# Sigmoids as tanh and the recurrence's factor from a root of a tanh, in a two-block float32 kernel

**Trace summary.** One profiled execution on the slowest core, in us unless ns is written; L12 is line 12 of the kernel. 1 busy time (PEld: TensorE's weight loads), 2 busy tenths in 40 slices (PEclk: granted clock), 3 DMA queues, 4 the chain that ended last, 5 costly groups with the idle time before them and its releaser, 6 DMA issues.

```text
span 1394.5 us, 15819 instructions
## 1 busy us (share of the span) xinstructions
PE 1347.8 (97%) x6078; PEld 1078.2 (77%) x6078; DVE 846.1 (61%) x1121; ACT 636.2 (46%) x891; POOL 73.9 (5%) x71
## 2 busy tenths in 40 slices
PE   5999999999999999999999998999999998999998
PEld 4887666688868888888888887887866776777886
DVE  6548356799966666666667333545267776644444
ACT  4333667433234443333434222512368888745232
POOL 4000000000000020000000000300002220000000
PEclk8999999999999999999999999999999999999999
DMA  6522000133222222322223222332231121223321
GB/s 197 180 91 91 31 31 31 61 106 136 91 91 91 91 91 92 112 98 90 90 92 116 94 90 90 115 128 91 65 117 61 61 76 61 91 80 132 107 75 60
DMA packets 98283, 128.74 MB, mean 92 GB/s; under 512 B 2952, under 2 KB 80688, under 8 KB 97712
## 3 DMA queue, kind: packets, MB, share of 16 engines
q1 hardware_dynamic: 97648, 127.71, 27.4%
q10 hardware_dynamic: 576, 0.22, 0.1%
HBM read 121.63 MB, written 6.29 MB: 92 GB/s over the span
## 4 chain that ended last, share of the span: by engine, by line
PE 78%; ACT 8%; DVE 8%; issue 3%; DMA 1%; ACTq 1%; SPq 0%; DVEq 0%
PE PS L1548 77%; ACT WH L549 2%; PE PS L1615 1%; DVE WL L946 1%; DVE SMALL L1396 1%; ACT S2A L774 1%; DMA STAGE<-in_w_in 1%; DVE CACC L1068 1%; DVE S2A L1391 1%; DMA ROWS<-in_lru_lambda 0%; ACT S2B L774 0%; DVE S2B L1391 0%; ACT PT L785 0%; DVE SPB L1133 0%; ACTq L507 0%
## 5 line engine op out<-in xcount | busy, mean ns | idle before, releaser
L549 ACT ACTIVATE WH<-STAGE 128x1024 fp32r<-128x1024 f32 x214 | 225.6, 1056 | 495.8 <-PE PS L1548 483.7
L946 DVE TENSOR_TENSOR WL<-STAGE,WH 128x1024 fp32r<-128x1024 f32 x214 | 275.2, 1288 | 233.1 <-ACT WH L549 232.8
L1548 PE MATMUL PS<-XH,WH 128*128 128x512 f32 x960 | 382.7, 399 | 1.1 <-DVE ATT L1101 0.8
L1548 PE MATMUL PS<-XH,WL 128*128 128x512 f32 x960 | 374.3, 390 | 0.0
L1548 PE MATMUL PS<-XL,WH 128*128 128x512 f32 x960 | 374.2, 390 | 0.0
L1548 PEld LDWEIGHTS PS<-XH,WH 128*128 128x128 f32 x960 | 180.5, 188 | 45.1 <-issue 5.0
L1548 PEld LDWEIGHTS PS<-XL,WH 128*128 128x128 f32 x960 | 180.6, 188 | 38.9 <-issue 2.7
L1548 PEld LDWEIGHTS PS<-XH,WL 128*128 128x128 f32 x960 | 180.4, 188 | 38.1
L1548 PE MATMUL PS<-WH,XH 128*128 128x512 f32 x224 | 88.3, 394 | 5.4 <-DVE WL L946 5.4
L1548 PE MATMUL PS<-WH,XL 128*128 128x512 f32 x224 | 87.9, 392 | 0.0
L1548 PE MATMUL PS<-WL,XH 128*128 128x512 f32 x224 | 87.9, 392 | 0.0
(11 more groups left out here) (287 smaller groups left out, 1931.2 us busy)
## 6 DMA issues: line engine op xcount, KB each, us to landing
STAGE<-in_w_in SPq DMA_DIRECT2D x52, 1024.0 KB, 5.0
STAGE<-in_w_up SPq DMA_DIRECT2D x22, 1024.0 KB, 5.1
STAGE<-in_w_down SPq DMA_DIRECT2D x11, 1024.0 KB, 4.9
STAGE<-in_w_out SPq DMA_DIRECT2D x4, 1024.0 KB, 4.9
STAGE<-in_w_rnn_out SPq DMA_DIRECT2D x4, 1024.0 KB, 5.0
STAGE<-in_w_attn_out SPq DMA_DIRECT2D x4, 1024.0 KB, 5.0
STAGE<-in_w_o SPq DMA_DIRECT2D x4, 1024.0 KB, 5.0
XTOK<-in_x SPq DMA_DIRECT2D x4, 512.0 KB, 5.5
```

The source lines that it names most:

```text
L549: act.activation(ring(WH, n), staged(n), ACT.Copy).then_inc(hi_done, 1)
L946: dve.tensor_tensor(ring(WL, n), staged(n), ring(WH, n).bitcast(F32), ALU.subtract)\
L1548: return pe.matmul(out_, lhsT, rhs, start=start, stop=stop, skip_group_check=True)
```

**Starting point.**

| what | value |
|---|---|
| median of three runs | 1396.41 us |
| profiled execution | 1396.26 us, span 1394.5 us |
| TensorE (PE) busy | 1347.8 us, 97% |
| VectorE (DVE) busy | 846.1 us, 61% |
| ScalarE (ACT) busy | 636.2 us, 46% |
| GpSimd (POOL) busy | 73.9 us, 5% |
| granted TensorE clock, mean | 0.989 |

**Computes.**

```python
def rg_lru(u, w_a, b_a, w_x, b_x, lam):
    r = jax.nn.sigmoid(block_diag_linear(u, w_a, b_a).astype(jnp.float32))
    i = jax.nn.sigmoid(block_diag_linear(u, w_x, b_x).astype(jnp.float32))
    log_a = -LRU_C * r * jax.nn.softplus(-lam.astype(jnp.float32))
    a = jnp.exp(log_a)
    b = jnp.sqrt(-jnp.expm1(2.0 * log_a)) * (i * u.astype(jnp.float32))
    ...                                   # h[t] = a[t] * h[t-1] + b[t]
def second_block(...):
...
        u = causal_depthwise_conv_2(u, conv_w[l], conv_b[l])
        y_rnn = rg_lru(u, ...) * jax.nn.silu(g_rnn)
        q = apply_partial_rope(q, cos, sin)
        k = apply_partial_rope(k, cos, sin)
        y_attn = sliding_window_attention_with_sinks(q, k, v, attn_sinks[l]) * jax.nn.silu(g_attn)
        merged = (jax.nn.sigmoid(m_rnn) * jnp.einsum("bsr,rd->bsd", y_rnn, w_rnn_out[l])
                  + jax.nn.sigmoid(m_attn) * jnp.einsum("bsa,ad->bsd", y_attn, w_attn_out[l]))
        x = x + jnp.einsum("bsd,de->bse", merged, w_o[l])
```

**Patch.** The sigmoid s(x) becomes (1 + tanh(x/2))/2. With t = tanh(x/2) for the recurrence's gate r, log a = -4 softplus(-lambda) (1 + t): the factor 1/2 and the one go into the scale and the bias of the exponential and of the tanh that follows it. The factor sqrt(1 - a^2) was the root of tanh(-log a) (1 + a^2); it becomes (1 + a) times the root of tanh(-log a / 2) / 4, whose halving supplies the 1/2 of the input gate's sigmoid. ScalarE's square (L830) and VectorE's product with it (L1426) go; VectorE gets a product (a + 1) x root ahead of the scan. For the input gate and the output gate, GpSimd's one product becomes a product and a sum, and the 1/2 of the output gate goes into the draining of its tile from PSUM. In the lists the exponential and the tanh move from unit 4m to unit 4m + 1, the roots from unit 4m + 1 to units 7, 11, 15 and 18, and the scans to units 8, 9, 12, 13, 16, 17, 19 and 20. The first tap no longer waits for the product with the square.

```diff
--- before.py
+++ after.py
@@ -289,9 +289,8 @@
         ya_silu = sem("ya_silu")
 
         uc_first, uc_ready, bd_done = sem("uc_first"), sem("uc_ready"), sem("bd_done")
-        gate_ri, tanh_ready, a_exp, a_sq = sem("gate_ri"), sem("tanh_ready"), sem("a_exp"), sem("a_sq")
-        bsq_ready, bsqrt, iu_ready, h_ready = (sem("bsq_ready"), sem("bsqrt"), sem("iu_ready"),
-                                               sem("h_ready"))
+        gate_ri, tanh_ready, a_exp = sem("gate_ri"), sem("tanh_ready"), sem("a_exp")
+        bsqrt, iu_ready, h_ready = sem("bsqrt"), sem("iu_ready"), sem("h_ready")
         yr_ready, yg_sig, yg_ready = sem("yr_ready"), sem("yg_sig"), sem("yg_ready")
 
         s2_rcp = sem("s2_rcp")
@@ -477,7 +476,11 @@
 
             def rec_input(c):
                 pool.wait_ge(gate_ri, 2 * c + 2)
-                pool.tensor_tensor(II[c % 4][:], II[c % 4][:], UC[c % 2][:], ALU.mult)\
+                nonlocal n
+                pool.tensor_tensor(II[c % 4][:], II[c % 4][:], UC[c % 2][:], ALU.mult).then_inc(gchain, 1)
+                n += 1
+                pool.wait_ge(gchain, n)
+                pool.tensor_tensor(II[c % 4][:], II[c % 4][:], UC[c % 2][:], ALU.add)\
                     .then_inc(iu_ready, 1)
 
             def rec_gated(c):
@@ -491,7 +494,10 @@
                 rec_input(2 * m - 1)
                 pool.wait_ge(yg_sig, 2 * m)
                 g = GT[:, 2 * ((m - 1) % 2):2 * ((m - 1) % 2) + 2, :]
-                pool.tensor_tensor(g, g, SIG[:], ALU.mult).then_inc(yg_ready, 1)
+                pool.tensor_tensor(SIG[:], SIG[:], g, ALU.mult).then_inc(gchain, 1)
+                n += 1
+                pool.wait_ge(gchain, n)
+                pool.tensor_tensor(g, g, SIG[:], ALU.add).then_inc(yg_ready, 1)
                 if m > 1:
                     rec_gated(2 * m - 3)
                 rec_gated(2 * m - 2)
@@ -745,8 +751,9 @@
             lam = SMALL[:, S_SP8:S_SP8 + KD]
             link(act.activation(lam, col(V_LAM, KD), ACT.Exp, scale=-1.0))
             link(act.activation(lam, lam, ACT.Ln, bias=1.0))
-            act.activation(SMALL[:, S_NSP8:S_NSP8 + KD], lam, ACT.Copy, scale=-LRU_C)
-            link(act.activation(lam, lam, ACT.Copy, scale=LRU_C))
+            act.activation(SMALL[:, S_NSP8:S_NSP8 + KD], lam, ACT.Copy, scale=-LRU_C / 2)
+            link(act.activation(lam, lam, ACT.Copy, scale=LRU_C / 4))
+            link(act.activation(col(V_BA, 2 * KD), col(V_BA, 2 * KD), ACT.Copy, scale=0.5))
 
             for i in range(12):
                 hi(U_G + i + 4)
@@ -799,7 +806,6 @@
                 act.wait_ge(drained, DR_GR + 4 * (c // 2) + c % 2 + 1)
                 if c >= 2:
                     act.wait_ge(iu_ready, c - 1)
-                    act.wait_ge(bsq_ready, c - 1)
                 act.activation(UC[c % 2][:], UP2[:, c % 2, 4:516], ACT.Identity,
                                scale=col(V_CW2 + 3 * KD + c), bias=col(V_CB2 + c))\
                    .then_inc(uc_first, 1)
@@ -811,27 +817,24 @@
                     act.wait_ge(x1_out, 16)
                 if c >= 4:
                     act.wait_ge(h_ready, c - 3)
-                act.activation(RR[c % 4][:], PS[:, 2, :], ACT.Sigmoid, bias=col(V_BA + c))\
+                act.activation(RR[c % 4][:], PS[:, 2, :], ACT.Tanh, scale=0.5, bias=col(V_BA + c))\
                    .then_inc(gate_ri, 1)
-                act.activation(II[c % 4][:], PS[:, 3, :], ACT.Sigmoid, bias=col(V_BX + c))\
+                act.activation(II[c % 4][:], PS[:, 3, :], ACT.Tanh, scale=0.5, bias=col(V_BX + c))\
                    .then_inc(gate_ri, 1)
 
             def rec_exp(c):
 
                 act.wait_ge(gate_ri, 2 * c + 2)
                 act.activation(YR[:, c, :], RR[c % 4][:], ACT.Exp,
-                               scale=SMALL[:, S_NSP8 + c:S_NSP8 + c + 1]).then_inc(a_exp, 1)
+                               scale=SMALL[:, S_NSP8 + c:S_NSP8 + c + 1],
+                               bias=SMALL[:, S_NSP8 + c:S_NSP8 + c + 1]).then_inc(a_exp, 1)
                 act.activation(RR[c % 4][:], RR[c % 4][:], ACT.Tanh,
-                               scale=SMALL[:, S_SP8 + c:S_SP8 + c + 1]).then_inc(tanh_ready, 1)
-
-            def rec_a_square(c):
-                act.wait_ge(a_exp, c + 1)
-                act.wait_ge(iu_ready, c + 1)
-                act.activation(UC[c % 2][:], YR[:, c, :], ACT.Square).then_inc(a_sq, 1)
+                               scale=SMALL[:, S_SP8 + c:S_SP8 + c + 1],
+                               bias=SMALL[:, S_SP8 + c:S_SP8 + c + 1]).then_inc(tanh_ready, 1)
 
             def rec_root(c):
-                act.wait_ge(bsq_ready, c + 1)
-                act.activation(RR[c % 4][:], RR[c % 4][:], ACT.Sqrt).then_inc(bsqrt, 1)
+                act.wait_ge(tanh_ready, c + 1)
+                act.activation(RR[c % 4][:], RR[c % 4][:], ACT.Sqrt, scale=0.25).then_inc(bsqrt, 1)
 
             def rnn_hi(ks):
 
@@ -877,12 +880,10 @@
                     first_tap(2 * m + 1)
                 if j % 2 == 0 and j < 32:
                     window_exp(j // 2)
-                if q == 0 and 0 < m <= KD // 2:
+                if q == 1 and 0 < m <= KD // 2:
                     rec_exp(2 * m - 2)
                     rec_exp(2 * m - 1)
-                    rec_a_square(2 * m - 2)
-                    rec_a_square(2 * m - 1)
-                if q == 1 and 0 < m <= KD // 2:
+                if j in (7, 11, 15, 18):
                     rec_root(2 * m - 2)
                     rec_root(2 * m - 1)
                 if q == 3 and j < 16:
@@ -891,7 +892,7 @@
                         act.wait_ge(drained, DR_GR + 4 * m + 2 + c % 2 + 1)
                         if m:
                             act.wait_ge(yg_ready, m)
-                        act.activation(SIG[:, c % 2, :], GT[:, c % 4, :], ACT.Sigmoid)\
+                        act.activation(SIG[:, c % 2, :], GT[:, c % 4, :], ACT.Tanh)\
                            .then_inc(yg_sig, 1)
                 if h >= 0 and h % 16 in (1, 3, 5, 7):
                     merge_gates(h)
@@ -1419,15 +1420,11 @@
                     else:
                         ins.then_inc(uc_ready, 1)
 
-            def rec_square(c):
-
-                dve.wait_ge(a_sq, c + 1)
-                dve.wait_ge(tanh_ready, c + 1)
-                dve.scalar_tensor_tensor(RR[c % 4][:], UC[c % 2][:], 1.0, RR[c % 4][:], ALU.add,
-                                         ALU.mult).then_inc(bsq_ready, 1)
-
             def rec_scan(c):
+                dve.wait_ge(a_exp, c + 1)
                 dve.wait_ge(bsqrt, c + 1)
+                link(dve.scalar_tensor_tensor(RR[c % 4][:], YR[:, c, :], 1.0, RR[c % 4][:], ALU.add,
+                                              ALU.mult))
                 dve.wait_ge(iu_ready, c + 1)
                 link(dve.tensor_tensor(RR[c % 4][:], RR[c % 4][:], II[c % 4][:], ALU.mult))
                 dve.tensor_tensor_scan(YR[:, c, :], YR[:, c, :], RR[c % 4][:], 0.0, ALU.mult, ALU.add)\
@@ -1465,7 +1462,12 @@
                         dst = GT[:, 2 * (m % 2) + q - 2, :]
                         if m >= 2:
                             dve.wait_ge(yr_ready, 2 * m + q - 5)
-                    dve.tensor_tensor(dst, PS[:, j % 2, :], RBC[:], ALU.mult).then_inc(drained, 1)
+                    if q < 2:
+                        ins = dve.tensor_tensor(dst, PS[:, j % 2, :], RBC[:], ALU.mult)
+                    else:
+                        ins = dve.scalar_tensor_tensor(dst, PS[:, j % 2, :], 0.5, RBC[:], ALU.mult,
+                                                       ALU.mult)
+                    ins.then_inc(drained, 1)
                 elif h % 16 < 8:
                     if h >= 16:
                         dve.wait_ge(drained, DR_H + h - 7)
@@ -1503,17 +1505,12 @@
                     window_max(j // 2)
                 if j % 2 and j < 32:
                     window_rcp(j // 2)
-                if q == 1 and 0 < m <= KD // 2:
-                    rec_square(2 * m - 2)
-                    rec_square(2 * m - 1)
                 if q == 1 and j < 16:
                     rec_conv(2 * m)
                 if q == 2 and j < 16:
                     rec_conv(2 * m + 1)
-                if q == 3 and 0 < m <= KD // 2:
-                    rec_scan(2 * m - 2)
-                if q == 0 and 1 < m <= KD // 2 + 1:
-                    rec_scan(2 * m - 3)
+                if j in (8, 9, 12, 13, 16, 17, 19, 20):
+                    rec_scan((8, 9, 12, 13, 16, 17, 19, 20).index(j))
                 if j in (18, 19, 21, 22):
                     rnn_low({18: (0, 1, 2), 19: (3, 4), 21: (5, 6), 22: (7,)}[j])
                 if j in (35, 36, 37):
```

**Predicted.** TensorE, busy 149.0 of the recurrence's 160 us, nearly sets the pace; its 11 us of gaps end with ScalarE's late copy to PT. About 8.5 of 11 us back gives 1388.0 us, range 1384.0 to 1395.5.

**After the run.** Slower: a run takes 0.88% more time than it did.

The changed kernel took 1408.84 us (median of four runs, 1405.03 to 1409.94), the kernel before, measured beside it, 1396.51 us (four runs, 1395.83 to 1397.12): a ratio of 1.0088, interval 1.0076 to 1.0100. The forecast of 1388.0 us was wrong in direction. The profiled execution took 1408.72 us and its span is 1407.0 us.

What follows compares the result with a forecast made beforehand.

Steps and rivals of the forecast that it cites:

- account of VectorE (3 below): In the recurrence's loop, VectorE was to keep its number of products; no extra time was given for it.
- price of the sums (4): GpSimd's twelve sums, 20 us, mostly in its idle time, would lengthen or move VectorE stalls like one of 2.32 us.
- ScalarE loses eight table loads and the squares, about 15 us: On ScalarE, eight table loads go (10.3 us), four ahead of sigmoids and four for Exp; squares add 4.5 us.
- ScalarE's late copy of the attention weights to PT: In the recurrence's 160 us, this copy ends TensorE's gaps, 11 us in all; about 8.5 us was expected back.
- the exponentials standing behind the copy: Exponentials and tanhs (about 2.5 us) follow PT; with the squares gone, PT comes about 3.6 us earlier each fourth unit.
- one held operation, of four elements: On VectorE, it lasted 2.32 us, until GpSimd's product ended, and the exponentials waited; sums would lengthen or move such stalls.
- The strongest rival: Three sums stall each round's maximum-to-exponentials chain about 5 us: 20 us against 15 saved, about 1401 us; slower: 0.07.

**Why the prediction was wrong: the sums and the scans met in one unit.**

**The main cause.** The kernel lost 12.3 us (1408.84 against 1396.51 us, ratio 1.0088, interval 1.0076 to 1.0100) because two parts of the change meet on VectorE. The new order puts a scan with its two products into unit 4m + 1, where VectorE already has a convolution's three taps, and it releases GpSimd's longest run of work into the same unit. GpSimd's sums and products read SBUF, and beside them VectorE's operations with two inputs in SBUF are held: the product ahead of the scan took 2.87 us beside a sum instead of 0.68, and three taps took 5.35 us, where they took 4.33 us with the sums left out, beside a product of GpSimd alone, and 2.33 us in the kernel before with GpSimd idle. VectorE then comes late to the next window's result and maximum; the exponentials waited up to 9.5 us for it (4.4 before), and TensorE with them. Runs with one part put back, each against the kernel before as measured beside it, show that it takes both: without the sums the ratio is 1.0013 (1.0001 to 1.0024), with the order of before 0.9978 (0.9965 to 0.9992), with neither sums nor new order 0.9978 (0.9966 to 0.9989). Against the last, the sums alone cost nothing measurable, the order alone 0.35%, and both 1.10%: about 0.75%, or 10.5 us, comes only when they are together. The steps of the prediction that failed are therefore its account of VectorE (3 below) and its price of the sums (4): it counted VectorE's operations without asking in which unit they fall, and GpSimd's sums by GpSimd's idle time.

**That the sums hold VectorE by their reads is shown.** With each sum replaced by a fill of about the same length, which reads nothing, the kernel took 1398.66 us (ratio 1.0016, 1.0005 to 1.0026), as without sums (1397.38 us), and the product beside a fill ran at 0.68 us. VectorE was busy 848.4 us in that execution, 852.2 us without sums and 862.6 us with them. The Trainium skill, "SBUF — State Buffer", section "Who interferes with whom", states that a VectorE instruction with two SBUF inputs contends with a GpSimd instruction that reads SBUF, not with one that only writes it; this trace agrees (2.87 us beside a sum, 0.68 beside a fill).

**That unit 4m + 1 is where it hurts is shown in part.** With only the second scan of two of the loop's four rounds (a round is four units) moved one unit on, and all sums kept, the kernel took 1400.77 us against 1394.87 us (1.0050, interval 1.0029 to 1.0071): about half of the loss went. The longest wait for the maximum fell from 9.5 to 6.0 us. The move also took the product away from the sums, so it does not show how much the place alone is worth.

The steps of the prediction, one by one:

1. *ScalarE loses eight table loads and the squares, about 15 us.* Right in size: loads fell from 20 to 12 in three groups of lines (L774, L814 and L834 before; L781, L820 and L837 after), and ScalarE's busy time over the execution fell by 13.0 us. But seven of the eight went at the exponentials and one at the gates, where four and four were forecast. Tanh ran without a load of its own where Exp's table stood. The Trainium skill, "ScalarE: Activation LUTs", section "Table sets: the hidden batching unit", places tanh in exp's set, and the trace agrees. A small part came back: with a bias from SBUF the exponentials and tanhs went from 709 to 803 ns, 1.5 us over sixteen.
2. *ScalarE's late copy of the attention weights to PT is what holds TensorE, so most of 11 us comes back.* Too large. With the order of before and no sums, where ScalarE's shorter list is left, the kernel took 1392.93 us against 1395.94, ratio 0.9978: 3 us, not 8.5. The forecast also counted on the exponentials standing behind the copy, which they do not in that run; with them there (new order, no sums) nothing came back at all, 1397.38 us against 1395.94, though there unit 4m + 1 was crowded as well. In the run that gained 3 us TensorE still waited 6.6 us for PT (10.1 before), while the exponentials waited 20.3 and 8.9 us for VectorE (13.5 and 8.9 before). So a shorter list on ScalarE left those waits; that the copy is late partly because of them is read from the traces.
3. *VectorE keeps its number of products.* True of the number, and yet the first of the two steps that failed, because the count was compared and not the place: two short products left unit 4m + 1 and a scan with two products came in, 2.6 us for 1.3, beside 2.3 us of taps. Even without the sums the new order took 0.35% more than the old one.
4. *The sums lie mostly in GpSimd's idle time.* The second step that failed. The idle time of GpSimd was the wrong thing to look at: the price is VectorE's, 10.4 us of its busy time (862.6 us, against 852.2 without the sums). The prediction knew one held operation, of four elements, and its length of 2.32 us; it did not carry it to the large ones. In fact that four-element operation got shorter on average (815 to 409 ns), and the holding is found at the taps (750 to 1039 ns) and at the product (1464 ns, where the product that it replaced took 685). Not all of that is the sums': without them, beside GpSimd's products alone, the taps took 946 ns and the product 941 in the new order.
5. *The strongest rival: sums that stall the maximum, 1401 us.* The direction and the engine were right, and the loss was larger, 12.3 us instead of 5. It was priced as new stalls of the maximum itself, when what grew was the work in front of it. The prediction gave a slower kernel a chance of 0.07.

The group means of step 4 are these, 1030 to 1190 us (busy us, mean ns | idle before), first of the kernel before:

```profile
L1414 DVE SCALAR_TENSOR_TENSOR UC<-UP,VEC,UC 128x512 f32<-128x512 f32 x21 | 15.8, 750 | 1.6 <-ACT UC L803 1.1
...
L1401 DVE TENSOR_SCALAR SMALL<-SMALL 128x4 f32<-128x4 f32 x10 | 8.1, 815 | 0.3
...
L1426 DVE SCALAR_TENSOR_TENSOR RR<-UC,RR 128x512 f32<-128x512 f32 x8 | 5.1, 685 | 0.3 <-issue 0.3
```

and of the kernel after:

```profile
L1415 DVE SCALAR_TENSOR_TENSOR UC<-UP,VEC,UC 128x512 f32<-128x512 f32 x21 | 21.8, 1039 | 3.4 <-ACT UC L809 2.8
L1426 DVE SCALAR_TENSOR_TENSOR RR<-YR,RR 128x512 f32<-128x512 f32 x7 | 10.2, 1464 | 0.0
...
L1402 DVE TENSOR_SCALAR SMALL<-SMALL 128x4 f32<-128x4 f32 x9 | 3.7, 409 | 0.3
```

**What stays open.** How much of the 12.3 us is TensorE's clock (below) was not separated by a run. The stretch from the first copy to PT to the eleventh (us, then busy us of PE, PEld, DVE, ACT, POOL; granted clock, DMA share, GB/s), first of the kernel before and then of the kernel after:

```profile
1036.14:1196.66 160.52, 149.50 (x725) 111.91 (x725) 119.32 (x180) 137.57 (x259) 30.41 (x20) 1.00 0.21 69
```

```profile
1035.86:1209.03 173.17, 156.34 (x724) 115.45 (x724) 135.78 (x180) 124.36 (x243) 57.57 (x32) 0.95 0.20 64
```

For the same matmuls (725 and 724 in the trace) TensorE is idle 5.8 us longer and busy 6.8 us longer. So the clock's part is at most about 6.8 us, an estimate from these two rows. Most of it need not have cost time: in the chain of work that ended last, TensorE stands in this stage only from 1181.9 us on, behind its last long wait, where the lower clock cost about 2.5 us (below). The clock can thus have added to the loss, but it fell at waits that were there first, and does not begin them. Why the new order is slower even without the sums was read from the traces only (the taps at 946 ns beside GpSimd's product, and the scan behind them) and not tried by itself.

**What to carry to other kernels.**

Here work that went to an idle GpSimd was paid on VectorE, with 10 to 12 us of busy time for twelve sums, because it read SBUF while VectorE had operations with two SBUF inputs. So look in the trace at what VectorE does in those microseconds, not at GpSimd's idle time. When a change moves work between units of a loop, add up each engine's list unit by unit; an equal total says nothing if one unit is overfull and its list ends in something that others wait for. And test the arithmetic and the order apart: here the arithmetic with its old order was 0.22% faster, and the two together 0.88% slower.

**What the runs showed of the hardware that was not expected.**

In the loop of the recurrence TensorE's clock fell at waits of TensorE, and stayed low after work was back. In the kernel after, TensorE waited 5.49 us for PT; the windows around it (columns as in the rows above):

```profile
1178.00:1181.00 3.00, 0.00 (x0) 0.00 (x0) 2.01 (x4) 3.00 (x6) 0.00 (x0) 0.91 0.00 0
1181.00:1183.00 2.00, 1.10 (x6) 0.34 (x6) 1.97 (x5) 1.98 (x2) 0.00 (x0) 0.50 0.00 0
1183.00:1185.00 2.00, 2.00 (x11) 1.19 (x9) 1.93 (x3) 1.99 (x5) 0.00 (x0) 0.50 0.43 149
1185.00:1187.00 2.00, 2.00 (x7) 1.61 (x6) 2.00 (x3) 2.00 (x4) 1.38 (x1) 0.50 1.08 371
...
1189.00:1191.00 2.00, 2.00 (x11) 1.65 (x10) 2.00 (x3) 0.19 (x1) 0.00 (x0) 1.00 0.00 0
```

```profile
1181.90 1.12 PE L1545 MATMUL PS<-PT,V 128*64 128x256 f32 x4 [5.49 <-ACT PT L792]
...
1185.99 0.63 PE L1545 MATMUL PS<-XH,WL 128*128 128x512 f32 x1
```

The granted clock is 0.50, the lower of its two levels (1.2 and 2.4 GHz), from 1181 us at the latest, still within the wait, until about 1187 us, and a product takes 0.63 us there instead of 0.39. TensorE had work again from 1181.90 us. So this wait cost its own length and, as an estimate, about 2.5 us more: half of the 5 us at the lower level with work. In the kernel before, with waits of TensorE for PT of 2.2 us at most, the clock stayed at 1.00 in the stage.
